# Adding the expert rows to the output in two column halves, and GpSimd waiting for the last landings itself

**Trace summary.** The page is one execution under the profiler, slowest core; times in us unless marked ns, Lnnn a source line. Parts: engine busy times, 40 slices in busy tenths (PEclk is TensorE's granted clock), DMA queues, the critical chain, the costliest instruction groups (busy, mean ns, idle before and its releaser), DMA issues.

```text
span 2269.9 us, 30685 instructions
## 1 busy us (share of the span) xinstructions
PE 2235.8 (98%) x10681; PEld 1828.9 (81%) x10681; DVE 1768.0 (78%) x1652; ACT 1238.6 (55%) x1154; POOL 429.3 (19%) x421
## 2 busy tenths in 40 slices
PE   7999999999999999999999999999999999999998
PEld 3888888888887887888788888888888888888886
DVE  6756655555646766757899999999999999999997
ACT  6322132222225624632777777777777777777774
POOL 3000000000221132102522222222212222223222
PEclk9999999999999999999999999999999999999999
DMA  8322223131321121146899999999999999999995
GB/s 301 121 93 93 98 88 130 56 130 57 105 98 38 38 75 38 57 149 215 310 360 367 374 373 375 386 367 371 381 362 372 370 369 383 370 376 372 385 365 199
DMA packets 135516, 542.98 MB, mean 239 GB/s; under 512 B 16131, under 2 KB 24467, under 8 KB 101390
## 3 DMA queue, kind: packets, MB, share of 16 engines
q1 hardware_dynamic: 123192, 516.30, 60.1%
q0 software_dynamic: 11952, 21.44, 3.9%
q10 hardware_dynamic: 296, 4.21, 0.5%
HBM read 533.79 MB, written 26.38 MB: 247 GB/s over the span
## 4 chain that ended last, share of the span: by engine, by line
PE 95%; DMA 2%; DVE 1%; POOL 1%; ACT 0%; issue 0%; SPq 0%; POOLq 0%; DVEq 0%
PE ps L2272 90%; PE ps L2828 1%; PE ps L2840 1%; PE ps L2619 1%; POOL list_d L865 1%; DMA ar<-h_d,ar 0%; DMA ar<-in_ctx 0%; PE ps L2564 0%; DMA out_x<-ar,cur 0%; DMA raw<-in_w_mod 0%; PE ps L2510 0%; PE ps L2384 0%; DVE nmx L1875 0%; ACT hhi L1026 0%; PE ps L2717 0%
## 5 line engine op out<-in xcount | busy, mean ns | idle before, releaser
L2272 PE MATMUL ps<-whi,yhi 128*128 128x512 f32 x1072 | 346.5, 393 | 0.1
L2272 PE MATMUL ps<-hhi,yhi 128*128 128x512 f32 x1072 | 342.6, 389 | 0.0
L2092 DVE TENSOR_TENSOR hlo<-raw,hhi 128x2048 fp32r<-128x2048 f32 x132 | 302.6, 2294 | 47.3 <-ACT hhi L1333 47.3
L1333 ACT ACTIVATE whi<-raw 128x2048 fp32r<-128x2048 f32 x132 | 253.5, 1921 | 98.9 <-PE ps L2272 98.9
L2092 DVE TENSOR_TENSOR wlo<-raw,whi 128x2048 fp32r<-128x2048 f32 x132 | 298.7, 2282 | 3.4 <-ACT whi L1333 1.9
L1333 ACT ACTIVATE hhi<-raw 128x2048 fp32r<-128x2048 f32 x132 | 253.1, 1918 | 76.5 <-PE ps L2272 76.5
L1450 DVE TENSOR_TENSOR wlo<-raw,whi 128x2048 fp32r<-128x2048 f32 x56 | 128.2, 2289 | 159.5 <-ACT whi L995 159.4
L2272 PEld LDWEIGHTS ps<-whi,yhi 128*128 128x128 f32 x1072 | 201.2, 188 | 53.9 <-issue 12.1
L2272 PEld LDWEIGHTS ps<-hhi,yhi 128*128 128x128 f32 x1072 | 201.2, 188 | 41.7
L2272 PE MATMUL ps<-whi,hhi 128*128 128x512 f32 x592 | 233.3, 394 | 0.0
L2272 PE MATMUL ps<-whi,hlo 128*128 128x512 f32 x592 | 230.8, 390 | 0.0
(11 more groups left out here) (355 smaller groups left out, 4436.6 us busy)
## 6 DMA issues: line engine op xcount, KB each, us to landing
raw<-in_exp_w SPq DMA_DIRECT2D x264, 1024.0 KB, 7.7
ar<-in_exp_w SPq DMA_DIRECT2D x132, 1024.0 KB, 7.6
raw<-in_w_in SPq DMA_DIRECT2D x44, 1024.0 KB, 5.0
raw<-in_w_mod SPq DMA_DIRECT2D x22, 1024.0 KB, 6.4
raw<-in_w_br_ret SPq DMA_DIRECT2D x8, 1024.0 KB, 5.0
ar<-in_x SPq DMA_DIRECT2D x8, 512.0 KB, 7.4
raw<-in_w_br_diff SPq DMA_DIRECT2D x4, 1024.0 KB, 5.1
raw<-in_w_out SPq DMA_DIRECT2D x4, 1024.0 KB, 9.6
```

Source lines behind the costliest of these rows:

```text
L1333: act.activation(e_whi[j % ESPL], e_raw[s], ACT.Copy).then_inc(e_hi, 1)
L2092: V.tensor_tensor(e_wlo[j % ESPL], e_raw[s], e_whi[j % ESPL].bitcast(F32), ALU.subtract).then_inc(e_lo, 1)
L2272: return pe.matmul(out, lhsT, rhs, start=start, stop=stop, skip_group_check=skip)
```

**Timings so far.**

| what | value |
|---|---|
| time, median of 3 | 2271.59 us |
| the profiled execution's own time | 2271.8 us |
| its span | 2269.9 us |
| TensorE busy | 2235.8 us (98%) |
| VectorE busy | 1768.0 us (78%) |
| ScalarE busy | 1238.6 us (55%) |
| GpSimd busy | 429.3 us (19%) |
| whole-row additions (line 924) | 32, mean 2794 ns, 89.4 us |
| median from issue to landing, the two last half additions | 4.0 us |

**Computes.**

```python
order = jnp.argsort(expert_flat)              # token/expert pairs, sorted by expert
...
def expert_block(args):                       # 128 gathered rows of one expert
    xblk, e = args
    hh = xblk @ w1[e] + b1[e]
    ...
    return act @ w2[e] + b2[e]

yb = lax.map(expert_block, (xb, block_e)).reshape(rows, d)
y = jax.ops.segment_sum(yb * row_gate[:, None].astype(yb.dtype), row_tok, num_segments=t + 1)[:t]
...
x_new = x_new + g_f * _moe(...)
```

**Patch.** Every addition to the output is made in two halves of 512 columns. Each half has its own semaphore for landings, and its own column of row numbers in a new tile `cur_rows`, which is copied from `half_rows` for each item. GpSimd's counting semaphore goes up by 5 for each item instead of 4. The last item's halves wait each for its own half, and they count in the same semaphores. GpSimd waits for the last landings at the end of its program, and SyncE no longer does.

```diff
-        y_added = sem("y_added")
+        y_added = [sem("y_added_left"), sem("y_added_right")]
...
-        last_added = sem("last_added")
...
+        cur_rows = sb("cur_rows", [P, 2], I32)
+        halves = a["out"].rearrange("t (c n) -> (t c) n", c=2)
...
-            sp.wait_ge(last_added, 32)
             sp.wait_ge(stored, 16 * LT)
...
             def scatter(i):
                 pool.wait_ge(y_out, i + 1)
                 hold()
-                pool.indirect_dma_start(a["out"], bass.IndirectOffsetOnAxis(ap=cur[:, 0:1], axis=0),
-                                        F(A_Y, D), None, bounds_check=L - 1, oob_is_err=False,
-                                        compute_op=ALU.add).then_inc(y_added, 16)
+                for c in range(2):
+                    pool.indirect_dma_start(halves, bass.IndirectOffsetOnAxis(ap=cur_rows[:, c:c + 1], axis=0),
+                                            F(A_Y, D)[:, c * COL:(c + 1) * COL], None, bounds_check=2 * L - 1,
+                                            oob_is_err=False, compute_op=ALU.add).then_inc(y_added[c], 16)
 
             def take_rows(k):
-                pool.wait_ge(y_added, k * 16)
+                for c in range(2):
+                    pool.wait_ge(y_added[c], k * 16)
+                pool.wait_ge(pool_m, k * 5 + 4)
                 hold()
+                pool.tensor_copy(cur_rows[:, :], half_rows[:, :]).then_inc(pool_m, 1)
                 pool.tensor_copy(cur[:, :], soon[:, :]).then_inc(cur_ready, 1)
...
             def last_rows():
-                pool.wait_ge(pool_m, n_items * 4)
+                pool.wait_ge(pool_m, end * 5 + 4)
                 pool.wait_ge(gathered, n_items * 16 + 32)
                 hold()
                 for c in range(2):
                     pool.wait_ge(half_out, c + 1)
-                    if c == 0:
-                        pool.wait_ge(y_added, end * 16)
+                    pool.wait_ge(y_added[c], end * 16)
                     hold()
                     pool.indirect_dma_start(halves, bass.IndirectOffsetOnAxis(ap=half_rows[:, c:c + 1], axis=0),
                                             F(A_GS, D)[:, c * COL:(c + 1) * COL], None, bounds_check=2 * L - 1,
-                                            oob_is_err=False, compute_op=ALU.add).then_inc(last_added, 16)
+                                            oob_is_err=False, compute_op=ALU.add).then_inc(y_added[c], 16)
+                for c in range(2):
+                    pool.wait_ge(y_added[c], n_items * 16)
+                hold()
```

More of the change, by code:

```diff
@@ L885, in _ @@
             list_tile(3)
+            for c in range(2):
+                pool.tensor_scalar(cur_rows[:, c:c + 1], firsti[:, 0, 0:1], 2.0, float(c), ALU.mult, ALU.add).then_inc(pool_m, 1)
             pool.tensor_copy(cur[:, :], firsti[:, 0, :]).then_inc(cur_ready, 1)
@@ L914, in rows_of @@
                     "p o w -> p (o w)")).then_inc(pool_m, 1)
-                pool.wait_ge(pool_m, i * 4 + 2)
+                pool.wait_ge(pool_m, i * 5 + 2)
                 hold()
@@ L940, in item @@
                 next_sel(i, e1)
-                next_gather(i, code2, i * 4 + 1)
+                next_gather(i, code2, i * 5 + 1)
                 if between:
@@ L956, in _ @@
             next_sel(0, 1)
-            next_gather(0, 2, 1)
-            pool.sem_inc(pool_m, 3)
+            next_gather(0, 2, 3)
+            pool.sem_inc(pool_m, 2)
             pool.wait_ge(stored, 16 * LT)
@@ L968, in _ @@
             end = pool.value_load(count_i[0:1, 1:2], min_val=N_EXPERTS - 1, max_val=MAX_BLOCKS - 1)
-            halves = a["out"].rearrange("t (c n) -> (t c) n", c=2)
             def last_rows():
-                pool.wait_ge(pool_m, n_items * 4)
+                pool.wait_ge(pool_m, end * 5 + 4)
                 pool.wait_ge(gathered, n_items * 16 + 32)
@@ L2258, in last_low @@
                     lo_e(end + 1, j)
-                dve.wait_ge(pool_m, end * 4 + 2)
+                dve.wait_ge(pool_m, end * 5 + 2)
                 for c in range(2):
```

**Forecast.** TensorE was taken to bound the kernel through the expert items. Items at 0, the split alone worth 0.1 us, and a GpSimd drain of 1 us after the landings put the span's end 3.4 us earlier: 2268.2 us, range 2266.8 to 2273.5.

**Effect.** Change in run time: +0.18%.

The kernel became slower by about 3.9 us: 2275.20 us, the median of 20 runs (2273.49 to 2277.11), against 2271.29 us (20 runs of the kernel before). The ratio is 1.0018 with a 95% interval of 1.0011 to 1.0024. The time lies outside the predicted range of 2266.8 to 2273.5 us.

What follows compares the result with a forecast made beforehand.

Steps and rivals of the forecast that it cites:

- the drain is long mostly because its transfers are in flight: Program end: GpSimd's drain, 8.35 us before, guessed at 1 us once entered after the landings; span ends 3.4 us earlier.
- the way to slower: Program end: GpSimd's drain costs its 6.7 us whenever entered, making a time of 2273.8 us; slower had chance 0.06.
- The items at 0: Expert items: the added GpSimd work is off TensorE's path and the added descriptors move no more bytes; 0 change.
- The split worth 0.1 us: Last item: with separate counts the right half starts at about 2261.35 as against 2261.43; split alone worth 0.1 us.

**Why the prediction was wrong.**

**The main cause.** The forecast was 2268.2 us, the measured time 2275.20 us. GpSimd's drain, the closing instruction of its program, costs 6.0 to 6.8 us from the moment it is entered even when every transfer has landed. With GpSimd waiting for the last landings first, that price is paid after them instead of beside them. With this wait alone moved and all additions whole, the kernel took 2274.27 us against 2271.26 us, 3.0 us more, and the drain lasted 6.73 us; with 11 us of idle work put between wait and drain it lasted 6.80 us. In the changed kernel it was entered at 2266.7 us and took 5.98 us, where the kernel before had entered it at 2261.36 us, while the last descriptors were still being written. What GpSimd does in its drain stays open.

**The step that failed: "the drain is long mostly because its transfers are in flight", so 1 us once they had landed.** The profile before could not tell this from a fixed price, since only one drain stood in it, 8.35 us long and overlapping both the writing and the transfer; the 1 us was a guess that no row gave. I had the fixed price as the way to slower, with 2273.8 us, but gave slower a chance of only 0.06. That rival's mechanism is what the runs showed, and its 6.7 us was the drain's length with the wait alone moved. The drain was also entered later than forecast, at 2266.7 instead of about 2265.4 us. The Trainium skill, page "VectorE: DVE Perf Modes", section "The DRAIN you can't avoid", gives boilerplate drains from the preamble and postamble a constant of about 12 ns on all five engines; whether it counts the drain at the end of a kernel's own program among them, it does not say. Here SyncE's drain took 13 ns and GpSimd's 5.98 to 8.35 us, so that figure does not hold for GpSimd's; the measurement decides.

**The items at 0: right inside the loop, wrong ahead of it.** TensorE was busy for 353.00 of 353.00 us in the same stretch of the loop before and after, with GpSimd's work up from 85.82 to 109.16 us. The forecast had put two half additions at 1.55 us of GpSimd each, as at the end of the program; in the items they took 2.37 us each on average, 4.7 us for an item instead of 2.8 us before, and even so TensorE had no pause in them. I had overlooked the two small operations that make the first item's row numbers ahead of the loop. They took 3.60 us of GpSimd ahead of a gather for which TensorE was waiting already (1.7 us before the change). With the halves alone, and SyncE's wait as before, this wait was 2.6 and 2.4 us in two traces, and the kernel, measured twice, took 2273.12 and 2274.59 us, against 2271.26 and 2271.35 us; with the two operations moved behind the gather's issue it took 2271.51 us. In the trace of the changed kernel itself the loss was smaller: the wait was no longer than before, 1.6 us, but TensorE left it 0.41 us later, and VectorE's last work came 0.43 us later. The two costs measured alone, 3.0 us for the moved wait and 1.9 or 3.2 us for the halves, do not add up to the 3.9 us. Most of it is the moved wait; that the rest is the delayed gather is argued and not shown, since the changed kernel was not run with the two operations alone moved.

**Two operations of one column for 3.60 us.** They ran while VectorE subtracted without a pause, 2.2 to 2.3 us for each subtraction; two operations of the same size took 0.34 us together where VectorE read one of its inputs from the accumulators, `ps` (at 2111.20 us of the trace before). The Trainium skill, page "SBUF — State Buffer", section "SBUF: two separate sides", says that VectorE and GpSimd share a pair of ports, and that a VectorE operation with two SBUF inputs and a GpSimd operation that reads SBUF shut each other out of it: whichever starts first holds it for its whole instruction. That fits the durations; no run here tests it.

**The split worth 0.1 us: right.** The right half of the last item went out 0.90 us after its data instead of 0.97 us. A gain of this size is too small to show in the times: with SyncE waiting as before and the two early operations behind the gather, the halves took 2271.51 us against 2271.35 us. The landing of the addition before did hold the left half, as forecast, but the right half, released by its own data, sets the end.

**What to carry to other kernels.**

Before a wait is moved to another engine, look at what that engine must still do after it: a drain or other closing work that ran beside the last transfer is put behind it. Let the engine with the shortest end do the last waiting; here SyncE's drain takes 13 ns and GpSimd's some 6 us at the least. And small preparations belong behind the issue of a transfer that somebody waits for, not ahead of it: here two operations of one column took 3.60 us there.

**What the runs showed of the hardware.**

GpSimd's closing drain took 5.98, 6.73 and 6.80 us when it was entered with every addition landed, 0.2 to 0.6 us behind the last landing as well as more than 11 us behind it. Entered right behind the last issue, with transfers under way, it took 7.82 to 8.35 us, 6.6 to 7.1 us of it after the last descriptors were written. ScalarE's drain took 2.11 us and SyncE's 13 ns in these programs.
